# Attention by pairs of heads with the pool and Fourier products between them

### What is the reference?

```python
D_MODEL, SEQ, CTX_LEN, DEPTH = 1024, 256, 256, 2
N_Q_HEADS, N_KV_HEADS, HEAD_DIM, WINDOW = 8, 2, 64, 128

def latent_attention(q, k, v, kc, vc, sink):       # per block of 128 queries
    s_lat = einsum('bnqhgd,bnkhd->bhgnqk', qb, kb) * HEAD_DIM ** -0.5
    s_lat = where((abs(rel) <= WINDOW) & inside, s_lat, NEG_INF)
    s_ctx = einsum('bnqhgd,bchd->bhgnqc', qb, kc) * HEAD_DIM ** -0.5
    p = softmax(concatenate([s_lat, s_ctx, sink_column]))   # the sink has no value row
    return p_lat @ vb + p_ctx @ vc

def context_attention(qc, kc, vc, sink):           # keys of the context alone, no window
    ...

def multiscale_pool(u, pool_w, pool_scale):        # windows 2, 4, 8, 16, one for each 64 columns
    pooled = win_sum / cnt - ug
    return einsum('btgc,gcd->btgd', pooled, pool_w).reshape(B, T, POOL_WIDTH) * pool_scale

def fourier_mix(f):                                # 4 groups of 64 columns
    return fft2(fg, axes=(1, 3), norm='ortho').real

def merge_branches(...):
    y = (g_a * (o_attn @ w_br_attn) + g_p * (multiscale_pool(pool_in, ...) @ w_br_pool)
         + g_f * (fourier_mix(four_in) @ w_br_four))
    return y @ w_out
```

### What does the change do?

- A unit is now a pair: one block of queries and the heads c and c + 4, whose rows lie in the lower and upper 64 partitions. In layer 0 wide and narrow pairs alternate. There are 16 pairs in layer 0 and 8 in layer 1.
- The scores stay in their two PSUM banks: the window is added in place on the one block of 128 keys that it cuts, the maximum of both heads is taken by one reduction from the banks, and ScalarE takes the exponents straight from the banks with the scale and the shift inside the activation.
- The normalising pass is left out: the turning is an fp32 matmul of the exponents against a diagonal of the inverse sums (`inverse_of`), which VectorE makes from the identity. One half of the turned exponents is copied by ScalarE, the other by VectorE.
- The pool and Fourier products are 16 steps in layer 0 (8 in layer 1), one ahead of each pair in TensorE's order, and the stage of their own and its barrier go. The first merge weights are split in the middle of the pairs.

In the diff "..." stands for removed lines of the two functions above; empty lines are left out.

```diff
@@ -1137,20 +1137,56 @@
                     nc.vector.tensor_copy(k.natural[:, b, h * half:h * half + cols], k.ps[:, 2 * b + h, 0:cols]).then_inc(copied, 1)
-def attention_stage(k, q_tokens, reload=()):
-    nc, keys = k.nc, SEQ + CTX
-    units = [(b, h) for b in range(q_tokens // P) for h in range(QH)]
+def attention_stage(k, q_tokens, ahead, reload=()):
+    nc, keys, groups = k.nc, SEQ + CTX, len(POOL_WINDOWS)
+    blocks = [b for first in range(TB) for b in range(first, q_tokens // P, TB)]
+    pairs = [(b, c) for first in range(0, len(blocks), q_tokens // SEQ) for c in range(QC)
+             for b in blocks[first:first + q_tokens // SEQ]]
+    n = len(pairs)
     scale = float(HD) ** -0.5
+    pool = k.const1("pool").rearrange("p (b g t) -> p b g t", b=TB, g=groups)
+    dft = k.const1("dft_time").rearrange("p (b t) -> p b t", b=TB)
+    pool_w = k.small1("pool_w").rearrange("p (a d) -> p a d", a=2)
+    steps = [(kind, s, a) for s in range(q_tokens // SEQ) for kind in ("timed", "pooled", "channeled", "mixed") for a in range(2)]
+    spare = k.qkT[:, 4, SEQ:2 * SEQ]
+    unsink = spare[:, 0:QH].rearrange("p (g c) -> p g c", g=2)
     def first_key(b):
         return 0 if b < TB else SEQ
-    with stage(nc, "scored", "masked", "max_ready", "exp_ready", "norm_step", "probs_ready", "turned",
-               "probs_turned", "weighed", "kept_high", "kept", "reloaded") as (
-            block, scored, masked, max_ready, exp_ready, norm_step, probs_ready, turned, probs_turned, weighed,
-            kept_high, kept, reloaded):
+    def key_cols(u):
+        return slice(first_key(pairs[u][0]), keys)
+    def scores_of(u):
+        return k.ps[:, 2 * (u % 2):2 * (u % 2) + 2, :]
+    def exps_of(u):
+        return k.exps[:, 2 * (u % 2):2 * (u % 2) + 2, :]
+    def turned_of(u):
+        return k.probsT[:, 2 * (u % 2):2 * (u % 2) + 2, :]
+    def inverse_of(u):
+        return k.qkT[:, 3 + u % 2, 0:SEQ].rearrange("p (g t) -> p g t", g=2)
+    def stat(u, what):
+        at = 16 + (u % 2) * 8 + 2 * what
+        return spare[:, at:at + 2]
+    def output(u):
+        b, c = pairs[u]
+        return k.ps[:, 6, 0:P], c, slice(b * P, (b + 1) * P)
+    def step_bank(t):
+        return k.ps[:, 6 if t == 1 else 7, :]
+    with stage(nc, "scored", "masked", "max_ready", "exp_ready", "norm_step", "inverse_ready", "turned", "first_kept", "second_kept",
+               "weighed", "kept_high", "kept", "step_made", "step_high", "step_kept", "ahead_high", "ahead_low", "reloaded") as (
+            block, scored, masked, max_ready, exp_ready, norm_step, inverse_ready, turned, first_kept, second_kept, weighed,
+            kept_high, kept, step_made, step_high, step_kept, ahead_high, ahead_low, reloaded):
+        ahead.split_ahead(ahead_high, ahead_low)
         if reload:
             @block.sync
@@ -1158,240 +1194,217 @@
                 sp.dma_start(*reload).then_inc(reloaded, 16)
                 sp.wait_ge(reloaded, 16)
...
         @block.tensor
         def _(pe):
             def score(u):
...
+                b, c = pairs[u]
                 if u >= 2:
...
+                    pe.wait_ge(exp_ready, 3 * (u - 2) + 2)
+                for i, (x, y) in enumerate(PASSES):
+                    for m in range(2):
+                        rows = slice(HD * m, HD * (m + 1))
+                        last = nc.tensor.matmul(scores_of(u)[:, m, key_cols(u)], k.qk_split[rows, x, 1 + c, b * P:(b + 1) * P],
+                                                k.qk_split[rows, y, 0, key_cols(u)], start=i == 0, stop=i == len(PASSES) - 1)
+                last.then_inc(scored, 1)
             def turn(u):
...
+                pe.wait_ge(inverse_ready, u + 1)
+                for m, copied in enumerate((first_kept, second_kept)):
+                    if u >= 1:
+                        pe.wait_ge(copied, u)
+                    for j in range(first_key(pairs[u][0]) // P, keys // P):
+                        last = nc.tensor.matmul(k.ps[:, 4 + m, j * P:(j + 1) * P], exps_of(u)[:, m, j * P:(j + 1) * P],
+                                                inverse_of(u)[:, m, :], start=True, stop=True)
+                    last.then_inc(turned, 1)
             def weigh(u):
...
+                out, _, _ = output(u)
+                pe.wait_ge(first_kept, u + 1)
+                pe.wait_ge(second_kept, u + 1)
+                if u >= 1:
+                    pe.wait_ge(kept, u)
+                else:
+                    pe.wait_ge(step_kept, 2)
+                first = first_key(pairs[u][0]) // P
                 for j in range(first, keys // P):
...
+                    for m in range(2):
+                        rows = slice(HD * m, HD * (m + 1))
+                        last = nc.tensor.matmul(out[rows, :], k.natural[:, j, rows], turned_of(u)[:, m, j * P:(j + 1) * P],
+                                                start=j == first, stop=j == keys // P - 1, skip_group_check=True)
                 last.then_inc(weighed, 1)
+            def make(t):
+                kind, s, a = steps[t]
+                out = step_bank(t)
+                if t >= 2:
+                    pe.wait_ge(step_kept, t if t > 2 else 1)
+                if kind == "timed":
+                    for b in range(TB):
+                        last = nc.tensor.matmul(out, k.natural[:, s * TB + b, KW + POOLW + a * P:KW + POOLW + (a + 1) * P],
+                                                dft[:, b, :], start=b == 0, stop=b == TB - 1)
+                elif kind == "pooled":
+                    if reload and t == 2:
+                        pe.wait_ge(reloaded, 16)
+                    for b in range(TB):
+                        for half in range(2):
+                            g = 2 * a + half
+                            last = nc.tensor.matmul(out[HD * half:HD * (half + 1), 0:SEQ],
+                                                    k.natural[:, s * TB + b, KW + g * HD:KW + (g + 1) * HD],
+                                                    pool[:, b, g, :], start=b == 0, stop=b == TB - 1, skip_group_check=True)
+                elif kind == "channeled":
+                    for part in range(2):
+                        last = nc.tensor.matmul(out[:, 0:SEQ], k.const1("dft_chan")[:, part * P:(part + 1) * P],
+                                                k.qkT[:, a, part * SEQ:(part + 1) * SEQ], start=part == 0, stop=part == 1)
+                else:
+                    for half in range(2):
+                        rows = slice(HD * half, HD * (half + 1))
+                        last = nc.tensor.matmul(out[rows, 0:SEQ], pool_w[rows, a, :], k.qkT[rows, 2, a * SEQ:(a + 1) * SEQ],
+                                                start=True, stop=True)
+                last.then_inc(step_made, 1)
             score(0)
             score(1)
...
+            make(0)
+            make(1)
+            for u in range(n):
+                if u + 2 < len(steps):
+                    make(u + 2)
+                if u + 2 < n:
                     score(u + 2)
                 turn(u)
                 if u >= 1:
                     weigh(u - 1)
...
+            weigh(n - 1)
         @block.vector
         def _(dve):
...
+            def shift(u):
+                b, c = pairs[u]
                 dve.wait_ge(scored, u + 1)
+                if b < TB:
+                    other = slice((TB - 1 - b) * P, (TB - b) * P)
+                    window = k.const1("window")[:, b * 2 * SEQ:(b + 1) * 2 * SEQ][:, other]
+                    nc.vector.tensor_tensor(scores_of(u)[:, :, other], scores_of(u)[:, :, other],
+                                            window.unsqueeze(1).broadcast_to([P, 2, P]), ALU.add).then_inc(masked, 1)
+                    dve.wait_ge(masked, sum(1 for b, _ in pairs[0:u + 1] if b < TB))
+                nc.vector.reduce_max(stat(u, 0), scores_of(u)[:, :, key_cols(u)], AX_X).then_inc(max_ready, 1)
+                dve.wait_ge(max_ready, 3 * u + 1)
+                nc.vector.scalar_tensor_tensor(stat(u, 1), stat(u, 0), -scale, unsink[:, :, c], ALU.mult, ALU.min).then_inc(max_ready, 1)
+                dve.wait_ge(max_ready, 3 * u + 2)
+                nc.vector.tensor_tensor(stat(u, 2), stat(u, 1), unsink[:, :, c], ALU.subtract).then_inc(max_ready, 1)
+            def invert(u):
+                dve.wait_ge(exp_ready, 3 * u + 3)
+                nc.vector.tensor_tensor(stat(u, 3), stat(u, 3), stat(u, 2), ALU.add).then_inc(norm_step, 1)
+                dve.wait_ge(norm_step, 2 * u + 2)
+                nc.vector.reciprocal(stat(u, 3), stat(u, 3)).then_inc(norm_step, 1)
+                dve.wait_ge(norm_step, 2 * u + 3)
                 if u >= 2:
...
+                    dve.wait_ge(turned, 2 * (u - 1))
+                nc.vector.tensor_tensor(inverse_of(u), k.const("ident").unsqueeze(1).broadcast_to([P, 2, P]),
+                                        stat(u, 3).unsqueeze(2).broadcast_to([P, 2, P]), ALU.mult).then_inc(inverse_ready, 1)
+            def copy_second(u):
```

(119 more changed lines are left out.)

107 lines of the change are left out of this document (removed).

### What did one profiled run look like?

The page is one execution under the profiler, slowest core; times in us unless marked ns, Lnnn a source line. Parts: engine busy times, 40 slices in busy tenths (PEclk is TensorE's granted clock), DMA queues, the critical chain, the costliest instruction groups (busy, mean ns, idle before and its releaser), DMA issues. The chain is left out here.

```text
span 3128.8 us, 51619 instructions
## 1 busy us (share of the span) xinstructions
PE 3008.4 (96%) x17532; PEld 2645.9 (85%) x17532; DVE 2349.3 (75%) x4923; ACT 1418.6 (45%) x2797; POOL 628.4 (20%) x556
## 2 busy tenths in 40 slices
PE   7899999999999999899999999999999999999999
PEld 5758877888778999778987899999789987999998
DVE  5577787877665687656978888788666888887887
ACT  5354334333446565565366433333565276333332
POOL 0000000000000000255253222222356071222221
PEclk7999999999989999899999999999999999999999
DMA  6105553446223555434617999999334609998996
GB/s 218 55 20 191 188 181 129 148 135 195 78 71 123 160 175 185 150 113 136 212 57 263 327 360 355 328 358 351 131 108 151 225 8 344 347 358 329 353 360 251
DMA packets 176411, 643.46 MB, mean 206 GB/s; under 512 B 20352, under 2 KB 20736, under 8 KB 175360
## 3 DMA queue, kind: packets, MB, share of 16 engines
q1 hardware_dynamic: 138672, 504.62, 46.7%
q0 software_dynamic: 36864, 134.23, 11.7%
q10 hardware_dynamic: 720, 2.71, 0.2%
HBM read 640.44 MB, written 1.05 MB: 205 GB/s over the span
## 5 line engine op out<-in xcount | busy, mean ns | idle before, releaser
L374 ACT ACTIVATE split<-ring 128x512 fp32r<-128x512 f32 (+1 forms) x644 | 397.4, 624 | 620.7 <-PE ps L258 585.8
L258 PE MATMUL ps<-hT,split 128*128 128x512 f32 (+1 forms) x3504 | 631.1, 341 | 6.4 <-DVEq L358 3.4
L258 PEld LDWEIGHTS ps<-hT,split 128*128 128x128 f32 x3504 | 545.8, 191 | 91.5 <-DVE hT L649 11.8
L383 POOL TENSOR_TENSOR split<-ring,split 128x512 fp32r<-128x512 f32 x184 | 243.2, 1332 | 1449.5 <-ACT split L374 1444.8
L2862 PE MATMUL ps<-h2F,gates 128*128 128x192 f32 x3008 | 519.1, 326 | 0.0
L2862 PEld LDWEIGHTS ps<-h2F,gates 128*128 128x128 f32 x3008 | 498.2, 190 | 14.7
L383 DVE TENSOR_TENSOR split<-ring,split 128x512 fp32r<-128x512 f32 (+1 forms) x460 | 307.5, 679 | 233.8 <-ACT split L374 231.8
L2937 ACT ACTIVATE split<-ring 128x512 fp32r<-128x512 f32 x504 | 316.4, 629 | 290.7 <-PE ps L2879 256.2
L2852 POOL DMA_INDIRECT gates<-peer_rows,row_at x256 | 264.9, 1035 | 785.4 <-DVE row_act L3008 426.4
L3001 DVE TENSOR_TENSOR split<-ring,split 128x512 fp32r<-128x512 f32 x504 | 341.6, 689 | 102.6 <-ACT split L2937 99.3
L2875 PE MATMUL ps<-split,chunk 128*128 128x512 f32 x512 | 226.8, 443 | 4.2 <-DVE chunk L2970 4.0
(11 more groups left out here) (396 smaller groups left out, 4646.0 us busy)
## 6 DMA issues: line engine op xcount, KB each, us to landing
ring<-peer_v SPq DMA_DIRECT2D x256, 512.0 KB, 6.0
gates<-peer_u SPq DMA_DIRECT2D x200, 512.0 KB, 7.1
ring<-w_up SPq DMA_DIRECT2D x88, 512.0 KB, 3.7
ring<-w_choose SPq DMA_DIRECT2D x88, 512.0 KB, 4.1
ring<-w_mixing SPq DMA_DIRECT2D x68, 512.0 KB, 3.6
ring<-w_merge SPq DMA_DIRECT2D x64, 512.0 KB, 4.0
ring<-w_down SPq DMA_DIRECT2D x44, 512.0 KB, 3.6
mix_row_ring<-w_mod SPq DMA_DIRECT2D x40, 512.0 KB, 3.6
```

Source lines behind the costliest of these rows:

```text
L258: ins = nc.tensor.matmul(out, lhsT(a), rhs(b), start=first and n == 0, stop=last and n == len(PASSES) - 1)
L374: self.nc.scalar.activation(self.split[:, self.half_slot(s), 0, cols], self.ring[:, self.slot(s), cols], ACT.Copy).then_inc(self.high_read ...
L383: (ops or self.nc.vector).tensor_tensor(self.split[:, self.half_slot(s), 1, cols], self.ring[:, self.slot(s), cols], self.split[:, self.ha ...
```

### How long did it take before?

| | |
|---|---|
| median of 3 runs | 3136.24 us (3132.0 to 3138.7) |
| the profiled execution | 3130.6 us, span 3128.8 us |
| TensorE busy | 3008.4 us, 96% of the span |
| VectorE busy | 2349.3 us, 75% |
| ScalarE busy | 1418.6 us, 45% |
| mean granted TensorE clock | 0.974 of full speed |

### Faster or slower?

The edit saved 1.4% of the run time.

| | before | changed |
|---|---|---|
| median | 3134.12 us (4 runs, 3120.73 to 3138.70) | 3086.69 us (4 runs, 3081.38 to 3091.06) |
| ratio | | 0.9855, 95% interval 0.9819 to 0.989 |
| span of the profiled execution | 3128.8 us | 3089.3 us |
| TensorE busy | 3008.4 us, 96% | 2976.9 us, 96% |
| VectorE busy | 2349.3 us, 75% | 2318.9 us, 75% |

What follows compares the result with a forecast made beforehand. TensorE was taken to bound the two changed stages: pairs, products, fill and drain sum to 77 + 49 = 126 us instead of 160, a 33 us gain less a few us of waits, giving 3105 us, range 3090 to 3124.

Steps and rivals of the forecast that it cites:

- the fill and drain of 10 us in layer 0 and 9 us in layer 1: Both changed stages: time added for filling and draining, 10 us in layer 0's sum and 9 in layer 1's.
- pairs and products: Both stages' work: layer 0 pairs 49 us, pool and Fourier products 18; layer 1 pairs 31, products 9.
- TensorE sets the end of these stages, so what it saves comes off the whole: Attention, pool and Fourier stages: TensorE busy 142.6 of 159.7 us, products behind also TensorE's, so savings should shorten the kernel.
- Scores of a wide pair 0.9 us by overlapping row halves, weighing 1.0 by overlapping column halves, turning 2.0: TensorE's work per wide pair: scores about 0.9 us, fp32 turning 2.0 instead of 1.2, weighing 1.0 side by side.
- the bet on it: Scores of a wide pair: 0.9 us if both heads' 64-row halves run side by side, 1.6 if not.
- A wide pair 3.9 us, a narrow one (256 keys) 2.2; VectorE close behind but not ahead: TensorE per pair: wide 3.9 us against 5.0, narrow 2.2 against 3.3; VectorE needs about 3.6 for a wide pair.
- Layer 0 in 77 us, layer 1 in 49, together 126: Both changed stages, fill and drain included: 126 us instead of 160, a gain of 33 us.
- A few microseconds go to new waits between three equally loaded engines: Both stages: a few us of the 33 us gain would be lost to waits between three equally loaded engines.
- The clock as a danger only: Slower case: no row overlap, waits for VectorE's reduction, TensorE at low clock; stages 170 us, kernel 3146; slower 0.03.

### Why the gain was larger than predicted

**The main cause of the gain is that two heads use the two halves of TensorE's array at once.** In the changed kernel the six score instructions of a wide pair (one block of queries, two heads, 512 keys) take 0.96 us and the sixteen of weighing, the product with V, 1.09 us, what one head alone took before. With two heads of the same half as the pair, and TensorE's instructions the same in number and shape, they take 1.65 and 1.96 us; the two stages take 147.0 us instead of 118.1, and the kernel 3111.1 us instead of 3086.7. That is 28.9 us of the 41.6 us that the stages gained. That run also keeps its results in another shape (64 x 256 instead of 128 x 128), which costs VectorE 4.2 us; TensorE was busy for 141.3 of its 147.0 us, 32.3 us more than in the changed kernel, so it is TensorE's work that sets the difference. The Trainium skill says in TensorEngine Tiling (Array Packing), section "Key Properties", that different tiles can execute weight loads and matmuls in parallel; the trace agrees, with 1.65 against 0.96 us.

**The second cause is that the pool and Fourier products stand where TensorE waited.** With them back in a stage of their own, and the splitting of the first merge weights with them, the kernel took 3098.3 us and the stages 128.7 us, 10.6 us more: a wait of 3.2 us at the start of layer 0, half clock behind it, and a barrier of 1.0 us came back. With both causes taken away, the stages took 156.2 us against 159.7 before the change, so they add: 28.9 + 10.6 = 39.5 us apart, 38.1 together. The other 3.5 us are all that the rest of the change is worth there.

**The step of the prediction that failed is the fill and drain of 10 us in layer 0 and 9 us in layer 1.** The work beside it was sized well: pairs and products came to 107 us in the forecast, and TensorE was busy for 109.0 us. Its idle time was 4.7 and 4.4 us, 9.1 us instead of the 19. About half of the error is the overlap that the sum left out: the products made before the first turning lie inside the fill (3.70 + 1.08 us of them in layer 0, between the first scores at 132.35 and the first turning at 139.34), and the sum had both at full price. With the products in a stage of their own TensorE was idle for 13.9 us, so their place saves 4.8 us of idle time. The other 5 us of the 19 weren't there in that run either. The kernel before had 17.1 us of idle time, 10.4 of them waits for VectorE's normalised exponents in front of the turning; in the changed kernel the waits in front of the turning were 4.3 us.

Step by step:

- *TensorE sets the end of these stages, so what it saves comes off the whole.* Right: the stages gave 41.6 us in the profiled executions and the span 39.5.
- *Scores of a wide pair 0.9 us by overlapping row halves, weighing 1.0 by overlapping column halves, turning 2.0.* Right: starts are 0.89, 1.02 and 1.98 us apart. The overlap of row halves alone had not been seen in the trace before; the bet on it held. The order of the instructions has a part in the weighing: with the heads one after the other the scores kept their time, but a wide pair's weighing took 1.51 us from start to start instead of 1.02, against 1.9 with both heads in one half. The stages lost 3.8 us by that; the kernel's 3084.8 us don't show it.
- *A wide pair 3.9 us, a narrow one (256 keys) 2.2; VectorE close behind but not ahead.* Right in the middle of the layers, where the three stretches of a pair take 3.9 and 2.2 us together, counted from start to start. TensorE was busy for 109.0 of the 118.1 us and VectorE for 89.6. Near the end of each layer, when the products between the pairs have nearly run out, TensorE waited for VectorE, 1.4 us at most in layer 0 and 2.1 us in layer 1.
- *Layer 0 in 77 us, layer 1 in 49, together 126.* Too long by 8: 72.0 and 46.2, by the fill and drain above.
- *A few microseconds go to new waits between three equally loaded engines.* Too dear as a term of its own: in the middle of layer 0, over 45.7 us, TensorE had no idle time at all, and the 4.3 us of waits for VectorE at the ends are inside the 9.1 us.
- *The clock as a danger only.* Missed as a gain. The kernel before ran 14.6 us in layer 1 at 0.50 of the clock after a wait of 2.2 us, and its stage had a mean of 0.86; the changed kernel fills that wait and starts both layers at 1.00. It isn't free of it: behind the wait of 2.1 us near the end of layer 1 the clock fell to 0.50 again for a short stretch, and that layer's mean was 0.96. With the wait of the kernel before filled by three idle products, its two stages got 4.6 us shorter, 5.3 us less in layer 1 and 0.6 more in layer 0.

The forecast was 3105 us, 18.3 us above the median of 3086.7, and the stages are only a part of that. They gave 41.6 us where 31 were forecast for the kernel, 10.4 us more; 2.1 us went back elsewhere. The other 10 us are spread between executions: the profiled one of the kernel before, 3130.6 us, lies 5.6 us below the median that the forecast started from, and the profiled one of the changed kernel, 3091.1 us, lies 4.4 us above its own.

A part of that spread can be placed. The work of the first 120 us is the same in all eight kernels that were profiled. In five executions, the kernel before and the changed one among them, it had a granted clock of 0.83 to 0.87 and the attention of layer 0 began at 131.3 to 133.4 us; in three it had 0.91 to 0.93, and the attention began at 122.6 to 123.6 us, 8 to 11 us sooner. The three are the kernel before with its wait filled, the changed kernel with normalising and transposes put back, and the one with both causes taken away, whose whole time of 3120.9 us was 12.6 us below the kernel before although its stages were only 3.5 us shorter. In the same way the whole kernel with the filled wait went from 3135.9 to 3119.8 us, 9.7 us of it ahead of the stages in the profiled execution. So differences of about 10 us in the whole time are read from the stages here. What decides which clock an execution gets at its start is left open, and so is whether the change has a part in it.

The medians agree with this as far as they go. The kernel before took 3119.3 to 3122.9 us in four runs at a mean clock of 0.977 to 0.979, but mostly 3130 to 3140 us at 0.971 to 0.975; the changed kernel had 0.977 to 0.981 in all of its four. At like clocks the difference is about 35 us (3121 against 3086.5, means of four runs each); the rest of the 47.4 us between the medians goes with the clock.

The diagonal of inverse sums doesn't show as a gain in time. With the normalising pass and the transposes put back, the kernel took 3082.6 us, and the stages 114.7 us instead of 118.1: the diagonal spares VectorE 7 us and costs TensorE 14, and TensorE was the one that counted. The exponents straight from the banks weren't taken out alone; they are part of the 3.5 us that the rest of the change is worth.

### What carries over to other kernels?

Look for small products that use half of the array's rows or columns and have a partner that uses the other half; issue both in one stretch, alternating, and count the pair at the time of one. Before adding a stage's fill and drain to a sum, see which independent products will stand in them, and don't carry over idle time that belonged to waits which the change takes away. A wait of two or three microseconds is to be priced with the clock behind it: here the turning after a wait of 3.2 us took 3.78 us instead of 2.05.

### What did the runs show of the hardware?

- **Halves overlap out of program order, but not over any distance.** With all of one head's weighing (64 columns) ahead of the other's, and a pool product for 64 columns behind, the records show product instructions starting between weighing instructions that stand earlier in the program. Heads in sequence cost nothing for three and three score instructions (0.97 us) and for four and four of weighing (0.66 us); for eight and eight they took 1.58 us instead of 1.09, and 1.96 with both heads in one half. The Trainium skill says in TensorE: Matmul & The Clock Gate, section "The mechanism", that matmuls start and end in program order; the starts recorded here disagree for different halves of the columns, and the measurement decides.
- **The low clock follows short waits, and moves.** In the kernel before, TensorE waited 2.2 us and then had half clock for 14.6 us of layer 1. With the wait filled the stretch behind it ran at 0.99, but layer 0 met a half-clock stretch of 6.6 us at the end of its narrow units instead, and took 97.2 us as against 96.5.
- **The same work isn't always granted the same clock.** The same first 120 us had a granted clock of 0.83 to 0.87 in five executions and of 0.91 to 0.93 in three, and the stages behind them began up to 11 us apart, 9 us on one and the same chip.
- **A wide reduction from the banks costs a little less than two.** One over two banks (1024 scores) took 1.22 us, one over 512 took 0.69.
